# Order of the values products on TensorE and of VectorE's work in the state-space groups of a two-layer hybrid backbone

## The edit

On TensorE the values products of a pair come behind the first projection piece of their slot. On VectorE, in each state-space group: the two gate products (z) come ahead of the low half of a weight tile; the sum of the two directions' decays and its product with C-B for chunk 0 come in the second state step, behind the state; in the output chunks, the product with C-B for the next chunk comes at the chunk's head, and its low half ahead of the sum y3.

```diff
             weighted_lo(g, 0)
             weighted_lo(g, 1)
-            if not last:
-                ssm_weight_lo(w, 1, 0)
             for n in range(2):
                 x = slice(512 * (1 - n), 512 * (2 - n))
                 dve.wait_ge(s_z_tanh, 2 * g + n + 1)
                 V_.scalar_tensor_tensor(sz[:, x], thz[:, x], 1.0, psS[:, x], ALU.add, ALU.mult).then_inc(s_z_silu, 1)
+            if not last:
+                ssm_weight_lo(w, 1, 0)
             dve.wait_ge(s_group_columns, g + 1)
...
                 if i + 2 < STEPS:
                     weighted_lo(g, i + 2)
-                if i == 0:
+                if i == 1:
                     decay_sum(g, 0)
                     cb_times(g, 0)
...
                 n = LT * g + c
 
+                if c < LT - 1:
+                    cb_times(g, c + 1)
                 dve.wait_ge(s_x_d, n + 1)
                 dve.wait_ge(s_y_chunk, n + 1)
                 V_.tensor_tensor(y2, ybank[1][:, 0:GW], xD[:, c % 2], ALU.add).then_inc(s_y_diag_d, 1)
...
                                  ALU.mult).then_inc(s_y_off_scaled, 1)
                 if c < LT - 1:
-                    cb_times(g, c + 1)
+                    cb_lo(g, c + 1)
                 dve.wait_ge(s_y_off_scaled, n + 1)
                 V_.tensor_tensor(y3, y1[:, 0:GW], y1[:, GW:2 * GW], ALU.add).then_inc(s_y_off_sum, 1)
-                if c < LT - 1:
-                    cb_lo(g, c + 1)
...
                 if s < SLOTS:
                     scores(r, s)
+                next_part(r, s, 0, last)
                 if s >= 3 and s % 2 and s < SLOTS:
                     values(r, (s - 3) // 2)
-                next_part(r, s, 0, last)
                 if 1 <= s <= SLOTS:
                     transposes(r, s - 1)
                 next_part(r, s, 1, last)
```

## The program it belongs to

```python
# layer 0, each head and block of 128 queries
s = q @ k.T * scale                      # masked in the windowed heads
p = softmax(concat(s_latent, s_context, sink))
y = (p @ v) * silu(gate)
# layer 1, each chunk, each direction
CB = C @ B.T
y_diag = (CB * Lm) @ x                   # Lm: exp of differences of running sums
y_off = (C @ h) * exp(acum)
h = exp(acum[-1]) * h + (B * w_end).T @ x
# after both directions
y = (y_fwd + y_bwd + d * x) * silu(z)    # then a norm over each group, and the output product
```

## The kernel as it stood

| | |
|---|---|
| time, median of 3 | 1581.81 us (1579.87 to 1582.45) |
| the profiled execution | 1583.93 us, span 1582.0 us |
| TensorE (PE) busy | 1421.7 us, 90% |
| VectorE (DVE) busy | 935.7 us, 59% |
| ScalarE (ACT) busy | 771.8 us, 49% |
| GpSimd (POOL) busy | 385.6 us, 24% |
| mean granted TensorE clock | 0.956 of full |

### Its profile

One profiled execution on the slowest core, in us unless ns is written; L12 is line 12 of the kernel. 1 busy time (PEld: TensorE's weight loads), 2 busy tenths in 40 slices (PEclk: granted clock), 3 DMA queues, 4 the chain that ended last, 5 costly groups with the idle time before them and its releaser, 6 DMA issues.

```text
span 1582.0 us, 23386 instructions
## 1 busy us (share of the span) xinstructions
PE 1421.7 (90%) x8440; PEld 1249.7 (79%) x8440; DVE 935.7 (59%) x1664; ACT 771.8 (49%) x1568; POOL 385.6 (24%) x324
## 2 busy tenths in 40 slices
PE   4999899999989989979995899999999999996797
PEld 4888888888888878758874688888888888885585
DVE  4595555565655665644205667877778777776322
ACT  4322445555545554533315555655656566564331
POOL 0000012112102112102333142424233241423143
PEclk9999899999999999979997899999999999996899
DMA  9243112211112111134402021211112121210531
GB/s 370 78 167 120 40 51 77 74 50 50 60 40 89 60 51 50 51 100 146 173 15 100 29 67 41 67 40 61 45 53 66 40 66 40 66 67 1 199 122 65
DMA packets 37956, 124.40 MB, mean 79 GB/s; under 512 B 5392, under 2 KB 5648, under 8 KB 37904
## 3 DMA queue, kind: packets, MB, share of 16 engines
q1 hardware_dynamic: 33296, 113.21, 20.8%
q10 hardware_dynamic: 4608, 10.49, 2.1%
HBM read 109.00 MB, written 14.68 MB: 78 GB/s over the span
## 4 chain that ended last, share of the span: by engine, by line
PE 55%; DVE 15%; issue 10%; ACT 9%; POOL 8%; DMA 3%; SPq 1%; DVEq 0%; POOLq 0%; ACTq 0%
PE psL L1808 13%; PE psL L2109 5%; PE psS L1793 4%; PE psC L1808 4%; PE psS L1794 3%; PE psS L1795 3%; POOL xw L1771 3%; PE psV L1793 2%; PE psV L1795 2%; PE psV L1794 2%; POOL Hlo L1777 2%; PE psL L1793 2%; DVE smax L1262 2%; PE psL L1795 2%; PE psL L1794 2%
## 5 line engine op out<-in xcount | busy, mean ns | idle before, releaser
L1655 POOL TENSOR_TENSOR wlo<-wraw,whi 128x1024 fp32r<-128x1024 f32 x64 | 153.3, 2396 | 549.3 <-ACT whi L597 450.6
L1808 PE MATMUL psL<-hhi,whi 128*128 128x512 f32 x304 | 125.7, 414 | 0.0
L1808 PE MATMUL psL<-hlo,whi 128*128 128x512 f32 x304 | 124.5, 410 | 0.0
L1808 PE MATMUL psL<-hhi,wlo 128*128 128x512 f32 x304 | 123.8, 407 | 0.0
L1293 DVE TENSOR_TENSOR PTlo<-psT,PThi 128x256 fp32r<-128x256 f32 (+3 forms) x96 | 68.2, 710 | 87.4 <-ACT PThi L740 86.0
L2109 PE MATMUL psL<-h1hi,whi 128*128 128x512 f32 x256 | 103.5, 404 | 0.0
L2109 PE MATMUL psL<-h1hi,wlo 128*128 128x512 f32 x256 | 101.8, 398 | 0.0
L2109 PE MATMUL psL<-h1lo,whi 128*128 128x512 f32 x256 | 101.5, 397 | 0.0
L1771 POOL TENSOR_TENSOR xw<-xt,GP 128x256 f32<-128x256 f32 x80 | 77.8, 999 | 89.4 <-DVE GP L1524 51.7
L1262 DVE TENSOR_REDUCE smax<-psS 128x1 f32<-128x256 f32 (+3 forms) x96 | 68.0, 708 | 51.3 <-PE psS L1795 51.3
L740 ACT ACTIVATE PThi<-psT 128x256 fp32r<-128x256 f32 (+3 forms) x96 | 58.7, 612 | 72.8 <-PE psT L1954 71.9
(11 more groups left out here) (415 smaller groups left out, 4592.9 us busy)
## 6 DMA issues: line engine op xcount, KB each, us to landing
wraw<-in_w_ssm SPq DMA_DIRECT2D x48, 512.0 KB, 3.3
wraw<-in_w_in SPq DMA_DIRECT2D x40, 512.0 KB, 4.1
wraw<-in_w_out SPq DMA_DIRECT2D x32, 512.0 KB, 3.9
ada<-in_w_ada SPq DMA_DIRECT2D x16, 512.0 KB, 14.3
wraw<-in_w_ada_late SPq DMA_DIRECT2D x16, 512.0 KB, 4.5
X<-in_xc SPq DMA_DIRECT2D x12, 512.0 KB, 9.7
y_spill<-Yst SPq DMA_DIRECT2D x16, 384.0 KB, 2.5
X<-y_spill ACTq DMA_DIRECT2D x16, 384.0 KB, 3.4
```

The costliest lines, as they stand in the source:

```text
L1655: G_.tensor_tensor(wlo[:, par], wraw[:, slot], f(whi[:, par]), ALU.subtract).then_inc(s_weight_lo, 1)
L1808: last = PE_.matmul(out, a, b, start=i == 0 and not shared, stop=i == 3 * KT - 1, skip_group_check=True)
```

## Expected

TensorE was taken to set the pace, losing time only in short waits for VectorE. Savings of 16, 9, 3 and 6 us sum to 34, less 4 for moved waits gives 30: 1552 us predicted, between 1537 and 1570.

## Measured

Run time went down by 3.4%.

| | before | after |
|---|---|---|
| time, median | 1581.86 us (1579.87 to 1582.45) | 1527.88 us (1522.18 to 1531.64) |
| span of the profiled execution | 1582.0 us | 1525.8 us |
| TensorE busy | 1421.7 us | 1400.5 us |
| mean granted TensorE clock | 0.956 | 0.967 |

The ratio is 0.9658, 95% interval 0.9626 to 0.9689: 54.0 us faster, where 30 were forecast and the range allowed 12 to 45.

What follows compares the result with a forecast made beforehand.

Steps and rivals of the forecast that it cites:

- the main mechanism: Where the change acts, TensorE sets the pace, losing time only in short waits for VectorE; work needed anyway covers most.
- the attention term: Attention loop: a projection part ahead of the values products covers 16 of 22.1 us waiting for the low half of probabilities.
- One premise: Attention loop: VectorE ends the low half late, behind rotary work and reciprocals, though its own data are older; no separate size.
- The state-space groups: Scan groups: VectorE's new order shortens TensorE's waits, counted as 9 us at the state, 3 at the gate, 6 at C-B.
- the new state: State-space groups: decay sum and C-B product moved one step later save 9 of 17.9 us, in seven loop groups.
- the gate: State-space groups: gate products ahead of the weight half take away most of a 3.8 us wait; 3 us counted.
- the product with C-B: Output chunks: ahead of the diagonal sum, it brings its low half forward some 0.65 us in ten waits of 11.1; 6 counted.
- took off 4: Whole change: 4 us subtracted from the 34 us sum for waits that move to the next dependency.
- The way to a slower time: Eight groups: delayed third state and norm cost a microsecond each, attention gain lost at the scores: 1590 us; slower 0.04.

## Afterwards

### Why the prediction fell short

**The direction and the main mechanism were right.** TensorE lost time in short waits for VectorE, and a projection part (a piece of the next head's projection) put ahead of the values products covers them. The main cause of the measured 54 us is this move: by itself it took the kernel from 1580.1 to 1545.54 us, 34.6 us, and with the wait put back ahead of the part, all else as in the change, the kernel took 1560.03 us, 32.2 us more than the change.

**The step that failed is the size of the attention term.** The values products waited 22.1 us for the low half of the probabilities, some of the gain was to come back at the scores, and the forecast counted "16 of 22.1 us". The move alone measured 34.6 us, and the loop got 37.3 us shorter. This is what the term had wrong.

- Waits: idle time of TensorE in the loop fell by 19.7 us. The wait for the low half fell by 16.4 us. That this is the 16 us counted is luck: 5.7 us stayed uncovered, and nothing came back at the scores, where the wait is 11.8 us before and after. Why the scores lost nothing was not tested. The values' wait for a variance, 5.3 us, was covered too and stood in no term, though VectorE takes the variance right behind the low half; 1.9 us came back at the transposes.
- Products behind a wait: in rounds at full clock, 132.5 us before and 126.3 after, busy time fell by 1.2 us beside 5.0 of idle time, some 5 us over the loop (an estimate). The first products behind a wait start 0.23 us apart, the later ones 0.12; the forecast priced a wait at its own length.
- The clock: in all, the same 3035 products were busy 17.5 us less, so that some 12 or 13 us are left for the clock (an estimate from the rounds at full clock). Before, TensorE did 26 products in the 7 us around the longest wait, 2.06 us, at a granted clock of 0.52, and 40 in another round at 1.00; in the change the loop's clock is 0.99 in place of 0.97. With the wait put back, 19.1 us of idle and 12.0 us of busy time returned together. With products that nothing reads in place of the waits, the clock stayed at 0.99 and the loop was 6.4 us shorter, though TensorE had 184 products more to do; the kernel's time fell by only 1.4 us. The trace of before held this: in the rows behind the wait the products start 0.21 us apart and not 0.12. The forecast had no term for it.

**One premise held for part of the waits only:** that the low half ends late behind other work while its own data are older. Before the four longest waits, at the rotary work, the high half that it needs had ended 2.5 us before VectorE came to the low half. In 17 of the other 18 it had ended at most 0.11 us before, so there the low half was late with its data. The projection part covers both kinds.

**The state-space groups came out as forecast:** 18 us expected, 15.7 us measured for VectorE's order alone (1564.4 us). By the waits of the traces the new state gave 7.6 us (forecast 9), the gate all of its 3.8 (3), the product with C-B 8.4 (6; its wait of before was 11.1 us in this trace and 9.2 in three other runs with the old order), while waits for the low half of the state and for the norm took back 2.3 and 1.1. With the 1.9 us at the transposes, 5.3 us of waits moved on, where the forecast took off 4.

**The way to a slower time did not happen.** It needed the third state to come late behind the moved decay sum. In a loop group TensorE did not wait for the third state; it waited 0.6 us for the fourth, against 1.4 us for the second before.

The parts measured alone add to 50.3 us; the other 3.7 are within the spread of the runs. How much the clock gives changes from one execution to the next: the unchanged attention loop took 522.7 us in the trace of before and 519.6 in that of VectorE's order alone. The two kernels with filled waits gained 2.1 and 1.4 us in all; with all six filled, a round at full clock took 133.4 us against 132.5, so what the loop gained came from the clock, and what exactly makes the clock fall stays open.

### What to carry to other kernels

Where an engine works its list in order, put work that is ready ahead of work whose operand comes late, if what follows needs both anyway; look for every wait of that item, not only the largest. Price a wait on TensorE by its length and by the spacing of the products behind it: where they run at half the rate, covering the waits of a whole loop can give back both, and the second part is less sure, as it varied from one execution to the next. Compare rounds at the same clock to tell the two apart. What is taken off for a next wait needs a row of its own: here nothing came back at the scores and 1.9 us at the transposes.

### What the runs showed of the hardware

The granted clock of TensorE fell to half at waits of 0.8 to 2.1 us, shortly before their end or up to 1.6 us behind it, in a loop in which TensorE was busy 91% of the time (478.17 of 523.00 us). The longest of these waits, some 2.06 us, comes once in each of four rounds; the clock fell there in three of them and stayed full in the second; in another execution of the same loop it stayed full in the fourth. Where that wait was filled with products that nothing reads, the clock stayed full behind it in all four, and fell at a wait of 0.8 us in two rounds, one of which had that fall before too. Over the seven traces the time at half clock in the loop goes with its idle time: 36, 30 and 26 us with 45, 45 and 44 us idle (before, VectorE's order alone, the wait put back), 23 with 37 and 13 with 28 (one wait and six waits filled), 9 with 25 (the values moved alone, and the whole change). It goes with it only roughly, and what exactly decides was not found out. Products of 256 columns start 0.21 us apart at the lower level and 0.12 at the higher.

The Trainium skill, page "TensorE: Matmul & The Clock Gate", section "What's actually happening", names two levels, 1.2 and 2.4 GHz; the two spacings, in a ratio of about 1.75, agree roughly. Its section "HAM oscillation — how this bites in real kernels" describes a kernel that falls back to the lower level again and again because short bursts of products alternate with waits. This case's trace agrees in kind, with waits of 0.8 to 2.1 us where the page's example has some 3 to 5 us: 26 products against 40 in the 7 us around one.
